# A latent key and value stage, its normalization moved behind the next stage's first products

## The chip, the cores and the metric

The kernel runs on one core of one Trainium2 chip. The metric is the device time of one execution in microseconds. The core has a matrix engine (PE, or TensorE), a vector engine (DVE), a scalar engine (ACT), GpSimd (POOL) and a queue that only issues transfers (SP). Each has its own instruction stream, worked in order; they wait for one another on semaphores. TensorE writes only into the accumulator memory PSUM, whose tiles here are `G` (two banks), `TB` (two banks) and `A` (four banks).

## The reference, cut to what matters

The reference runs two blocks of two layers over 256 tokens of width 1024. The change lies at the head of the last layer. There the stream `x` feeds two things: a latent from which keys and values are made later, and the first dense stage (a SwiGLU feed-forward).

```python
def shared_kv(x, w_down, kv_norm, w_up, cos, sin):
    h = x @ w_down                                        # 256 tokens x (256 + 64)
    c_kv = rms_norm(h[..., :KV_LORA_RANK], kv_norm)       # 256 columns: squares, mean, root, scale
    k_rope = rope(h[..., KV_LORA_RANK:], cos, sin)        # 64 columns: rotation by position
    kv = jnp.einsum('bsc,chd->bshd', c_kv, w_up)          # needs c_kv
    return kv[..., :QK_NOPE_DIM], k_rope, kv[..., QK_NOPE_DIM:]

for i in range(DEPTH):
    if i == N_A:
        k_nope, k_rope, v_shared = shared_kv(x, kv_w_down, kv_norm, kv_w_up, cos, sin)
    x = post_norm(x, 0.5 * swiglu(x, ffn1_w_in[i], ffn1_w_out[i]), ln_g[i, 0], ln_b[i, 0])
    ...   # in this layer: mla_mixer(x, ..., k_nope, k_rope, v_shared, cos, sin)
```

The dense stage needs `x`, not the latent. The keys and values are first used in the attention that follows the dense stage.

## The kernel before, in words

All stages are in one program; `stages()` lists them and `steps` gives each its place in the counts of the semaphores. Tokens lie in two tiles of 128 (`T = 2`). Each engine's block walks through `steps` and emits its share of each stage, so that the order within an engine is the order in which this code is written. Nothing reorders it.

The stages around the change are, by their names in the plan: `ln` (normalizes `x`, on DVE), `tr8` (TensorE turns `x` into `TB`, ACT copies it to `uT` as plain float32), `kvdown` (the latent), `trs8` (TensorE turns `x` again; ACT writes the rounded half `u_hi` at L2109 and DVE the rest `u_lo` at L2676), `ffn` (the dense stage), `ln`, `tr8` and `mla` (queries, keys, values and attention).

`kvdown` before: TensorE multiplies `uT` by `wide`, which holds the latent's weights, into `G`, one bank per token tile (`project`, L1715). ACT squares and sums each tile (L1831). DVE computes mean and epsilon (L2358), POOL the root (L2289), and DVE turns the 64 rotary columns (six linked operations, L2364 to L2369, and a copy at L3039) and scales the 256 others (L3041), for both tiles. TensorE, which had five filling products to do (`keep_clock`, a product of the identity that nobody reads), then turns the result into `TB` (L877), and ACT copies it to `ckvT` and `krT` (L1821).

A dense stage works in 11 units of 256 hidden columns. Its weights arrive by SP in two rings of two slots (`wide`, `down`). Each unit has four pieces of up weights and two of down weights. ACT rounds a piece to `w_hi` (L1904), DVE takes the rest `w_lo` (L2450), and TensorE forms each product from three (high by high, high by low, low by high; `mm3`). A unit is: 48 products into `G`, ACT's silu and DVE's product, four turnings (L1160), ACT's `hidden_hi` (L2034) and DVE's `hidden_lo` (L2616), and, one unit later, 24 products into `A`. The first four pieces are rounded by ACT in `trs8`, ahead of its `u_hi` copies; DVE takes rests 0 and 1 behind the first two `u_lo`, and rests 2 and 3 at the end. In its first unit a dense stage goes tile by tile, and each half of a tile waits for its `u_lo` and each piece for its `w_lo`.

SP issues loads in the order of the stages. A load into `wide` waits until the slot's former content has been used: unit 0's up weights go where the projection weights of the stage before the latent lay, and unit 1's where the latent's weights lie, so they wait for the latent's products.

The `tr8` ahead of `mla` begins on TensorE with `kv_up`: keys and values of half the heads from `ckvT`, read out by ACT (L2077). It runs while DVE still normalizes `x`.

## Time and profile before

| | us |
|---|---|
| median of 3 timed runs (2678.14 to 2679.74) | 2679.31 |
| the profiled execution | 2684.85 |
| its span | 2683.1 |
| PE busy in the span | 2556.5 (95%) |
| DVE busy | 1698.5 (63%) |
| ACT busy | 1307.3 (49%) |
| PE's share of the chain that ended last | 85% |

The span is what the trace covers; times in the rows are counted from its start. The profiled execution is one run, 0.2% above the timed median. PE's granted clock is given as a share of 2.4 GHz: 1.00 is 2.4 GHz, 0.50 is 1.2 GHz. A float32 product shows as two records, one for each pass.

### The profile page before, as it was taken

Reading aid. Unit: us, or ns where it says so; the run is one execution under the profiler, and the core shown is the slowest. Engines: PE = TensorE matmul, PEld = TensorE weight load, DVE = VectorE, ACT = ScalarE, POOL = GpSimd, SP = SyncE. Lnnn points to the kernel's source line nnn. Section 1 sums busy time; section 2 is a strip of 40 time slices with the busy share of each in tenths; the row PEclk is TensorE's granted clock in tenths of the full one; section 3 lists DMA queues with packets and bytes.
Section 4 is the critical chain, followed back from the end, with each engine's and each line's share of the span. In section 5 each row is a group of like instructions: output and inputs, shape, how many; then the busy total and the mean of one; then the engine's idle time right before and its main releaser. Section 6 shows DMA issues by size and latency. Waiting matters only on the chain.

```text
span 2683.1 us, 32068 instructions
## 1 busy us (share of the span) xinstructions
PE 2556.5 (95%) x11924; PEld 2005.1 (75%) x11924; DVE 1698.5 (63%) x1939; ACT 1307.3 (49%) x1663; POOL 74.7 (3%) x91
## 2 busy tenths in 40 slices
PE   6999998998999999999998999989998999999996
PEld 3667884656888888888876888878875887897884
DVE  2456545567999999999986544565554554455555
ACT  1333432326877877878863442444432443443441
POOL 1000001000000000000000000000000000000001
PEclk7999997999999999999999999999999999999998
DMA  8855548736999999999994552345534553426551
GB/s 341 280 173 190 188 168 314 276 111 238 384 357 353 362 358 351 363 343 364 361 323 142 187 196 95 110 154 188 188 118 153 188 188 118 134 76 235 188 172 47
DMA packets 316098, 608.64 MB, mean 227 GB/s; under 512 B 14705, under 2 KB 154001, under 8 KB 309314
## 3 DMA queue, kind: packets, MB, share of 16 engines
q1 hardware_dynamic: 309312, 583.14, 61.2%
q0 software_dynamic: 6384, 22.75, 2.3%
q8 instruction: 79, 1.29, 0.2%
q10 hardware_dynamic: 274, 1.05, 0.1%
q14 instruction: 49, 0.40, 0.0%
HBM read 605.83 MB, written 1.05 MB: 226 GB/s over the span
## 4 chain that ended last, share of the span: by engine, by line
PE 85%; DVE 7%; DMA 3%; ACT 2%; POOL 1%; issue 1%; SPq 0%; ACTq 0%; DVEq 0%
PE G L855 49%; PE A L855 28%; PE TB L855 4%; PE TB L877 1%; DMA down<-in_ada_w 1%; POOL small L2289 1%; DVE w_lo L2450 1%; PE TB L1160 1%; DVE small L2713 1%; DVE u_lo L2676 1%; DVE x_tok L2725 1%; PE TB L1243 1%; DMA down<-in_moe_w_down 1%; DMA wide<-in_ffn_w_in 1%; DVE x_tok L2702 1%
## 5 line engine op out<-in xcount | busy, mean ns | idle before, releaser
L855 PE MATMUL G<-w_hi,u_hi 128*128 128x512 f32 x1584 | 627.5, 396 | 9.3 <-DVE u_lo L2676 7.7
L855 PE MATMUL G<-w_hi,u_lo 128*128 128x512 f32 x1584 | 618.1, 390 | 0.0
L855 PE MATMUL G<-w_lo,u_hi 128*128 128x512 f32 x1584 | 617.8, 390 | 0.0
L2458 DVE TENSOR_TENSOR w_lo<-wide,w_hi 128x1024 fp32r<-128x1024 f32 x352 | 416.3, 1222 | 15.3 <-ACT w_hi L1914 4.3
L1914 ACT ACTIVATE w_hi<-wide 128x1024 fp32r<-128x1024 f32 x352 | 370.9, 1062 | 91.5 <-PE G L855 44.2
L855 PEld LDWEIGHTS G<-w_hi,u_hi 128*128 128x128 f32 x1584 | 297.9, 188 | 72.8 <-DVE w_lo L2450 8.1
L855 PEld LDWEIGHTS G<-w_hi,u_lo 128*128 128x128 f32 x1584 | 297.7, 188 | 64.1
L855 PEld LDWEIGHTS G<-w_lo,u_hi 128*128 128x128 f32 x1584 | 298.2, 188 | 59.8 <-issue 0.2
L855 PE MATMUL A<-w_hi,hidden_hi 128*128 128x512 f32 x792 | 309.6, 391 | 0.0
L855 PE MATMUL A<-w_hi,hidden_lo 128*128 128x512 f32 x792 | 308.5, 390 | 0.0
L855 PE MATMUL A<-w_lo,hidden_hi 128*128 128x512 f32 x792 | 308.2, 389 | 0.0
L2450 DVE TENSOR_TENSOR w_lo<-wide,w_hi 128x1024 fp32r<-128x1024 f32 x220 | 259.7, 1220 | 29.3 <-ACT w_hi L1904 28.6
L1904 ACT ACTIVATE w_hi<-wide 128x1024 fp32r<-128x1024 f32 x220 | 225.1, 1053 | 29.8 <-PE G L855 12.9
L2458 DVE TENSOR_TENSOR w_lo<-down,w_hi 128x1024 fp32r<-128x1024 f32 x176 | 212.8, 1224 | 34.6 <-ACT w_hi L1914 25.1
L2412 DVE TENSOR_TENSOR l_lo<-wide,l_hi 128x1024 fp32r<-128x1024 f32 x96 | 117.5, 1224 | 167.9 <-ACT l_hi L1866 167.9
L1914 ACT ACTIVATE w_hi<-down 128x1024 fp32r<-128x1024 f32 x176 | 184.9, 1063 | 43.3 <-PE G L855 30.7
L2616 DVE TENSOR_TENSOR hidden_lo<-TB,hidden_hi 128x512 fp32r<-128x512 f32 x50 | 34.6, 692 | 262.2 <-ACT hidden_hi L2034 262.2
L1866 ACT ACTIVATE l_hi<-wide 128x1024 fp32r<-128x1024 f32 x96 | 100.5, 1056 | 194.6 <-PE G L855 105.5
L855 PEld LDWEIGHTS A<-w_hi,hidden_lo 128*128 128x128 f32 x792 | 148.7, 188 | 31.2
L855 PEld LDWEIGHTS A<-w_hi,hidden_hi 128*128 128x128 f32 x792 | 148.7, 188 | 30.2
L855 PEld LDWEIGHTS A<-w_lo,hidden_hi 128*128 128x128 f32 x792 | 148.8, 188 | 30.1
L2034 ACT ACTIVATE hidden_hi<-TB 128x512 fp32r<-128x512 f32 x50 | 30.0, 599 | 253.3 <-PE TB L1160 253.3
(336 smaller groups left out, 3297.9 us busy)
## 6 DMA issues: line engine op xcount, KB each, us to landing
down<-in_moe_w_down SPq DMA_DIRECT2D x176, 512.0 KB, 8.2
wide<-in_ffn_w_in SPq DMA_DIRECT2D x88, 1024.0 KB, 7.5
wide<-in_moe_w_gate SPq DMA_DIRECT2D x160, 512.0 KB, 8.2
wide<-in_moe_w_up SPq DMA_DIRECT2D x160, 512.0 KB, 8.9
down<-in_ffn_w_out SPq DMA_DIRECT2D x44, 1024.0 KB, 8.5
down<-in_ada_w SPq DMA_DIRECT2D x40, 1024.0 KB, 6.4
wide<-in_w_in SPq DMA_DIRECT2D x24, 1024.0 KB, 7.6
wide<-in_fox_w_in SPq DMA_DIRECT2D x12, 1024.0 KB, 5.1
```

The source lines that it names most:

```text
L855: return nc.tensor.matmul(o, lhsT, rhs, start=start, stop=stop, skip_group_check=True)
L877: last = nc.tensor.transpose(TB[:, tg % 2, b * P:(b + 1) * P], block_in, ident)
L1160: last = nc.tensor.transpose(TB[:, (n.tg + j) % 2, f * S + t * P:f * S + (t + 1) * P], hid[:, 0, t, tok(f)], ident)
L1243: last = nc.tensor.transpose(TB[:, unit % 2, tok(f)], gated[:, unit % 2, tok(f)], ident)
L1866: nc.scalar.activation(ring[p % depth], wide[w % RW][:, q * 1024:(q + 1) * 1024], ACT.Copy) \
L1904: nc.scalar.activation(to[:, :], raw, ACT.Copy).then_inc(hi_ready, 1)
L1914: nc.scalar.activation(w_hi[at % RING][:, :], raw, ACT.Copy).then_inc(hi_ready, 1)
L2034: nc.scalar.activation(hth[:, :], TB[:, (n.tg + j) % 2, :], ACT.Copy).then_inc(act_ready, 1)
L2412: V.tensor_tensor(l_lo[at][:, :], wide[(n.w + slots[c]) % RW][:, q * 1024:(q + 1) * 1024], l_hi[at][:, :].bitcast(F32), ALU.subtract).then ...
L2450: V.tensor_tensor(w_lo[to][:, :], raw, w_hi[to][:, :].bitcast(F32), ALU.subtract).then_inc(lo_ready, 1)
L2458: V.tensor_tensor(w_lo[at % RING][:, :], raw_piece(n, at)[0], w_hi[at % RING][:, :].bitcast(F32), ALU.subtract).then_inc(lo_ready, 1)
L2616: V.tensor_tensor(htl[:, :], TB[:, (n.tg + j) % 2, :], hth[:, :].bitcast(F32), ALU.subtract) \
```

## The change

The stage `kvdown` keeps only its products and squares. The products go into `A` instead of `G`. ACT rounds the dense stage's first four pieces ahead of the squares. DVE takes all four rests ahead of the `u_lo`. Mean, rotation and scaling become a function `latent` on DVE, which the dense stage calls behind the `hidden_lo` of its first unit. The turning of the result becomes a stage of its own, `kvturn`, between the dense stage's `ln` and the `tr8` ahead of `mla`. The five filling products of `kvdown` go, and of the three at the end of `trs8` one is left. Two new semaphores, `kv_done` and `kv_read`, replace the counts that `G` gave; the later entries of `CLOCK_FILL` move up by one because the plan has one stage more.

```diff
         "router": dict(g=4, act=1, dve=3),
-        "kvdown": dict(g=2, tg=2, w=1, act=2, dve=3, pool=2),
+        "kvdown": dict(w=1, act=2, dve=3, pool=2),
+        "kvturn": dict(tg=2),
...
-        plan += [("tr8", "x"), ("mla", 0), ("trs16", "src"), ("out2", ("mla", 0))] if i else \
+        plan += [("kvturn", 0), ("tr8", "x"), ("mla", 0), ("trs16", "src"), ("out2", ("mla", 0))] if i else \
...
-              27: (4, 6, 0), 29: (0, 0, 1), 32: (4, 0, 0), 35: (4, 0, 0), 38: (4, 5, 0), 40: (0, 0, 3), 48: (3, 0, 2),
-              51: (4, 0, 0)}
+              27: (4, 6, 0), 29: (0, 0, 1), 32: (4, 0, 0), 35: (4, 0, 0), 38: (4, 5, 0), 40: (0, 0, 1), 49: (3, 0, 2),
+              52: (4, 0, 0)}
...
                 elif kind == "kvdown":
-                    fill(kview(I["kv_w_down_2"]), KD, KVLORA + ROPE, (g_done, n.g + 2))
+                    fill(kview(I["kv_w_down_2"]), KD, KVLORA + ROPE, (kv_done, T))
...
                 def down_product(j, c):
                     if j == 0:
                         pe.wait_ge(acc_free, n.free)
+                        if latent:
+                            pe.wait_ge(kv_read, T)
...
                 elif kind == "tr8":
                     if plan[index + 1][0] == "mla":
+                        pe.wait_ge(t_evac, n.tg)
                         kv_up(n, 0)
...
                     wv = slot(n.w, KD, KVLORA + ROPE)
+                    pe.wait_ge(acc_free, n.free)
                     for t in range(T):
-                        project(n.g + t, t, uT, KD, lambda k: wv[:, k, :], KVLORA + ROPE)
-                    pe.wait_ge(acc_free, n.free)
-                    keep_clock(5, A[:, 3, :])
-                    pe.wait_ge(dve_ready, n.dve + 3)
+                        for k in range(KD):
+                            last = mm(A[:, t, 0:KVLORA + ROPE], uT[:, k, tok(t)], wv[:, k, :], k == 0, k == KD - 1)
+                        last.then_inc(kv_done, 1)
+                elif kind == "kvturn":
+                    pe.wait_ge(dve_ready, steps[KV_AT][2].dve + 3)
                     transposes(n.tg, [ckv[:, t, tok(k)] for k in range(2) for t in range(T)])
                     transposes(n.tg + 1, [krd[:, t, :] for t in range(T)])
...
                     if next_kind == "ffn":
-                        for q in range(4):
-                            dense_rounder(m)(0, 0, q)
+                        if before != "kvdown":
+                            for q in range(4):
+                                dense_rounder(m)(0, 0, q)
...
                 elif kind == "kvdown":
+                    for q in range(4):
+                        dense_rounder(steps[index + 2][2])(0, 0, q)
                     for t in range(T):
-                        act.wait_ge(g_done, n.g + t + 1)
-                        sum_squares(n.g + t, t, 0, KVLORA, sg[:, t * KVLORA:(t + 1) * KVLORA], True)
+                        act.wait_ge(kv_done, t + 1)
+                        nc.scalar.activation(sg[:, t * KVLORA:(t + 1) * KVLORA], A[:, t, 0:KVLORA], ACT.Square,
+                                             accum_out=ssq[:, t, 0:1]).then_inc(act_ready, 1)
+                elif kind == "kvturn":
                     evac(n.tg, ckvT)
                     evac(n.tg + 1, krT, S)
...
                         product(c, 1)
                         turned(j, c)
+                        if after_first:
+                            after_first()
                         return
...
+            def latent(n):
+
+                dve.wait_ge(s_attn, 64)
+                for t in range(T):
+                    mean_eps(t, 1, KVLORA, n.act + 1 + t)
+                half = ROPE // 2
+                for t in range(T):
+                    cos = C("cos").rearrange("p (t c) -> p t c", t=T)[:, t, :]
+                    sin = C("sin").rearrange("p (t c) -> p t c", t=T)[:, t, :]
+                    link(rope((krd[:, t, 0:half], krd[:, t, half:ROPE]), A[:, t, KVLORA:KVLORA + half],
+                              A[:, t, KVLORA + half:KVLORA + ROPE], cos, sin, rinv[:, :, :].rearrange("p a b -> p (a b)")))
+                    link(V.tensor_copy(krd[:, t, ROPE:2 * ROPE], krd[:, t, 0:ROPE]))
+                    dve.wait_ge(pool_ready, n.pool + t + 1)
+                    V.scalar_tensor_tensor(out=ckv[:, t, :], in0=A[:, t, 0:KVLORA], scalar=rstd[:, t, 0:1], in1=kvnw,
+                                           op0=ALU.mult, op1=ALU.mult).then_inc(kv_read, 1)
+                dve.wait_ge(kv_read, T)
+                V.tensor_copy(nmax[0:1, 0:1], rstd[0:1, 0, 0:1]).then_inc(dve_ready, 1)
...
                         for i in range(T * groups):
-                            if i == groups:
+                            if i == (0 if before == "kvdown" else groups):
                                 early_rest(index, 0)
+                                if before == "kvdown":
+                                    early_rest(index, 1)
                             lower_half(kind, n, i, groups, before)
-                        early_rest(index, 1)
+                        if before != "kvdown":
+                            early_rest(index, 1)
...
-                elif kind == "kvdown":
-                    dve.wait_ge(s_attn, 64)
-                    for t in range(T):
-                        mean_eps(t, 1, KVLORA, n.act + 1 + t)
...
-                        V.scalar_tensor_tensor(out=ckv[:, t, :], in0=G[:, g % 2, 0:KVLORA], scalar=rstd[:, t, 0:1], in1=kvnw,
-                                               op0=ALU.mult, op1=ALU.mult).then_inc(g_read, 1)
-                    V.tensor_copy(nmax[0:1, 0:1], rstd[0:1, 0, 0:1]).then_inc(dve_ready, 1)
```

On TensorE, around the latent's products (`320` columns wide), before:

```order
L877 MATMUL TB<-con,x_tok 128x128 x8
L855 MATMUL G<-wide,arena 128x320 x16
L855 MATMUL A<-con 128x512 x5
L877 MATMUL TB<-con,arena 128x128 x6
L877 MATMUL TB<-con,x_tok 128x128 x16
L855 MATMUL G<-con 128x512 x3
L855 MATMUL G<-w_hi_59,u_hi 128x512
```

and now:

```order
L882 MATMUL TB<-con,x_tok 128x128 x8
L860 MATMUL A<-wide,arena 128x320 x16
L882 MATMUL TB<-con,x_tok 128x128 x16
L860 MATMUL G<-con 128x512
L860 MATMUL G<-w_hi_59,u_hi 128x512
```

Between the latent's products and the turning of `x` nothing is left, and one filling product stands ahead of the dense stage's first product instead of three. The same place on ACT (the squares write `silu_gate,small`; L1821 copies the turned latent; `w_hi` are the four roundings), before:

```order
L2131 ACTIVATE arena<-TB 128x4x128 x4
L1831 ACTIVATE silu_gate,small<-G 128x256 x2
L1821 ACTIVATE arena<-TB 128x512
L1821 ACTIVATE arena<-TB 128x256
L1904 ACTIVATE w_hi_59<-wide 128x1024
L1904 ACTIVATE w_hi_60<-wide 128x1024
L1904 ACTIVATE w_hi_61<-wide 128x1024
L1904 ACTIVATE w_hi_62<-wide 128x1024
L2109 ACTIVATE u_hi<-TB 128x4x128 x4
L2030 ACT_TABLE_LOAD
L2030 ACTIVATE silu_gate<-G 128x256
```

and now:

```order
L2142 ACTIVATE arena<-TB 128x4x128 x4
L1914 ACTIVATE w_hi_59<-wide 128x1024
L1914 ACTIVATE w_hi_60<-wide 128x1024
L1914 ACTIVATE w_hi_61<-wide 128x1024
L1914 ACTIVATE w_hi_62<-wide 128x1024
L2221 ACTIVATE silu_gate,small<-A 128x256 x2
L2120 ACTIVATE u_hi<-TB 128x4x128 x4
L2040 ACT_TABLE_LOAD
L2040 ACTIVATE silu_gate<-G 128x256
```

The roundings moved in front of the squares, and the two copies of the turned latent are gone from here. On DVE, in the dense stage's first unit, from its last rest of the first pieces on (`hidden` is the product behind silu), before:

```order
L2450 TENSOR_TENSOR w_lo_67<-wide,w_hi_61 128x1024
L2450 TENSOR_TENSOR w_lo_68<-wide,w_hi_62 128x1024
L2612 TENSOR_TENSOR hidden<-silu_gate,G 128x256
L2450 TENSOR_TENSOR w_lo_65<-wide,w_hi_59 128x1024
L2450 TENSOR_TENSOR w_lo_66<-wide,w_hi_60 128x1024
L2612 TENSOR_TENSOR hidden<-silu_gate,G 128x256
L2616 TENSOR_TENSOR hidden_lo<-TB,hidden_hi 128x512
L2450 TENSOR_TENSOR w_lo_67<-wide,w_hi_61 128x1024
L2450 TENSOR_TENSOR w_lo_68<-wide,w_hi_62 128x1024
L2450 TENSOR_TENSOR w_lo_69<-down,w_hi_63 128x1024
```

and now, up to the end of the first tile's rotation:

```order
L2627 TENSOR_TENSOR hidden<-silu_gate,G 128x256
L2631 TENSOR_TENSOR hidden_lo<-TB,hidden_hi 128x512
L2373 TENSOR_SCALAR small<-small 128x1 x2
L2379 TENSOR_TENSOR small<-A,con 128x32
L2380 TENSOR_TENSOR arena<-A,con 128x32
L2381 TENSOR_TENSOR arena<-arena,small 128x32
L2382 TENSOR_TENSOR small<-A,con 128x32
L2383 TENSOR_TENSOR arena<-A,con 128x32
L2384 TENSOR_TENSOR arena<-arena,small 128x32
L2800 COPY arena<-arena 128x64
L2802 SCALAR_TENSOR_TENSOR arena<-A,small,arena 128x256
L2379 TENSOR_TENSOR small<-A,con 128x32
```

The mean, rotation and scaling (18 rows for both tiles, with a last small copy) now stand between `hidden_lo` of unit 0 and the third rest of unit 1. On TensorE, from the dense stage's last products to the products of the queries, before:

```order
L855 MATMUL A<-w_lo_66,hidden_hi 128x512
L855 MATMUL A<-w_hi_60,hidden_lo 128x512
L855 MATMUL G<-arena,wide 128x256 x16
L855 MATMUL G<-wide,arena 128x512 x8
L877 MATMUL TB<-con,x_tok 128x128 x16
L855 MATMUL A<-wide,arena 128x384 x16
```

and now:

```order
L860 MATMUL A<-w_lo_66,hidden_hi 128x512
L860 MATMUL A<-w_hi_60,hidden_lo 128x512
L882 MATMUL TB<-con,arena 128x128 x6
L860 MATMUL G<-arena,wide 128x256 x16
L860 MATMUL G<-wide,arena 128x512 x8
L882 MATMUL TB<-con,x_tok 128x128 x16
L860 MATMUL A<-wide,arena 128x384 x16
```

The six turnings of the latent moved here, ahead of the first keys and values.

## Rows read from the trace of the kernel before

**Rows 1.** Chain that ended last, 2020 to 2100 us: start, length, what

```profile
2036.76 1.30 DVE x_tok L2725
...
2039.93 8.89 PE G L855 x32
...
2048.85 0.48 ACT silu_gate L1831 x2
...
2053.45 0.06 DVE small L3043
...
2053.56 0.67 PE TB L877 x4
...
2055.01 3.89 ACT w_hi L1904 x4
2058.90 0.50 ACT u_hi L2109
...
2060.13 0.14 issue
...
2062.20 14.70 PE G L855 x54
...
2078.48 10.89 PE G L855 x48
```

**Rows 2.** Instructions, 2025 to 2085 us: start, length, what, [idle before <-releaser]

```profile
2027.46 0.58 SPq L715 DMA_DIRECT2D wide<-in_ffn_w_in  x1
...
2049.35 0.15 DVE L2358 TENSOR_SCALAR small<-small 128x1 f32<-128x1 f32 x1 [4.05 <-ACT silu_gate L1831]
...
2055.18 1.10 PE L877 MATMUL TB<-con,x_tok 128*128 128x128 f32 x8 [0.74 <-ACT arena L1821]
...
2059.42 1.29 DVE L2676 TENSOR_TENSOR u_lo<-TB,u_hi 128x512 fp32r<-128x512 f32 x2 [5.92 <-ACT u_hi L2109]
...
2064.96 0.19 PEld L855 LDWEIGHTS G<-con 128*128 128x128 f32 x1 [0.24 <-issue]
```

**Rows 3.** Stretches, PE alone: length, busy (records), granted clock, DMA share, GB/s

```profile
2036.00:2038.00 2.00, 0.31 (x1) 1.00 0.00 0
2038.00:2040.00 2.00, 1.16 (x9) 1.00 0.17 27
...
2056.00:2058.00 2.00, 0.27 (x3) 0.92 1.07 401
...
2064.00:2066.00 2.00, 2.00 (x5) 0.88 0.00 0
412.00:438.00 26.00, 19.86 (x62) 0.51 1.03 396
```

**Rows 4.** Instructions of DVE, 2073 to 2116 us

```profile
2079.14 0.69 DVE L2616 TENSOR_TENSOR hidden_lo<-TB,hidden_hi 128x512 fp32r<-128x512 f32 x1 [1.38 <-ACT hidden_hi L2034]
2080.09 2.36 DVE L2450 TENSOR_TENSOR w_lo<-wide,w_hi 128x1024 fp32r<-128x1024 f32 x2 [0.26 <-ACT w_hi L1904]
```

**Rows 5.** Chain that ended last, 2225 to 2300 us

```profile
2247.07 5.50 PE A L855 x24
2252.57 13.79 PE G L855 x48
```

**Rows 6.** Instructions, 2243 to 2272 us

```profile
2260.47 1.28 DVE L2725 SCALAR_TENSOR_TENSOR x_tok<-x_tok,small,ln_params 128x1024 f32<-128x1024 f32 x1 [0.51 <-POOL small L2289]
```

**Rows 7.** SP's issues, 2040 to 2116 us

```profile
2049.25 0.58 SPq L715 DMA_DIRECT2D wide<-in_ffn_w_in  x1
2049.88 1.09 SPq L718 DMA_DIRECT2D down<-in_ffn_w_out  x1
```

**Rows 8.** Transfers issued 2049.6 to 2050 us and one still issuing: KB, us to landing

```profile
wide<-in_ffn_w_in SPq DMA_DIRECT2D x1, 1024.0 KB, 8.1
down<-in_ffn_w_out SPq DMA_DIRECT2D x1, 1024.0 KB, 10.0
```

**Rows 9.** Instructions of ACT, 2073 to 2116 us

```profile
2072.92 1.06 ACT L1904 ACTIVATE w_hi<-wide 128x1024 fp32r<-128x1024 f32 x1 [1.06 <-PE G L855]
```

More of the change, by code:

```diff
@@ L256, in woven @@
         return None
+    KV_AT = [kind for kind, _ in plan].index("kvdown")
     tied = {woven(i): i for i in range(len(plan)) if woven(i)}
@@ L518, in build @@
         gate_turned = sem("fox_gate_sums_read")
+        kv_done = sem("latent_products_done")
+        kv_squared = sem("latent_squares_read")
+        kv_read = sem("latent_read")
         s_attn = sem("attn_params_loaded")
@@ L1090, in run, with run_dense @@
                 last_down_product()
-            def run_dense(n, second_half):
+            def run_dense(n, second_half, latent):
                 def up_part(j, c, q, t):
@@ L1670, in _ @@
                 elif kind == "ffn":
-                    run_dense(n, second_half)
+                    run_dense(n, second_half, index == KV_AT + 2)
                 elif kind == "moe":
@@ L2605, in run_all, with run_dense @@
                     behind(at)
-            def run_dense(n, tail):
+            def run_dense(n, tail, after_first):
                 piece = resters(n, NU, 0, True)
@@ L2944, in _ @@
                 elif kind == "ffn":
-                    run_dense(n, partial(early_rest, index + 2) if split_in_tail(index) else None)
+                    run_dense(n, partial(early_rest, index + 2) if split_in_tail(index) else None, partial(latent, steps[KV_AT][2]) if index == KV_AT + 2 else None)
                 elif kind == "moe":
@@ L3027, in _ @@
                     V.tensor_scalar(crowded[:, :], gap[:, 0:1], float(P), None, ALU.is_gt).then_inc(dve_ready, 1)
-                elif kind == "kvdown":
-                    dve.wait_ge(s_attn, 64)
-                    for t in range(T):
-                        mean_eps(t, 1, KVLORA, n.act + 1 + t)
-                    half = ROPE // 2
-                    for t in range(T):
-                        g = n.g + t
-                        cos = C("cos").rearrange("p (t c) -> p t c", t=T)[:, t, :]
-                        sin = C("sin").rearrange("p (t c) -> p t c", t=T)[:, t, :]
-                        link(rope((krd[:, t, 0:half], krd[:, t, half:ROPE]), G[:, g % 2, KVLORA:KVLORA + half],
-                                  G[:, g % 2, KVLORA + half:KVLORA + ROPE], cos, sin, rinv[:, :, :].rearrange("p a b -> p (a b)")))
-                        link(V.tensor_copy(krd[:, t, ROPE:2 * ROPE], krd[:, t, 0:ROPE]))
-                        dve.wait_ge(pool_ready, n.pool + t + 1)
-                        V.scalar_tensor_tensor(out=ckv[:, t, :], in0=G[:, g % 2, 0:KVLORA], scalar=rstd[:, t, 0:1], in1=kvnw,
-                                               op0=ALU.mult, op1=ALU.mult).then_inc(g_read, 1)
-                    V.tensor_copy(nmax[0:1, 0:1], rstd[0:1, 0, 0:1]).then_inc(dve_ready, 1)
                 elif kind == "fox":
```

## The prediction

> **What bounds the kernel now.** I read the chain that ended last first, over the 80 us around the latent. The reader is to see that one stage hands over to the next without a gap: TensorE works on the latent's products from 2039.93 for 8.89 us, and from there the chain leaves TensorE [rows 1]. It goes to ACT's last square (2048.85), then to a run of small DVE instructions that ends at 2053.51, then to the turning of the latent (2053.56), then to ACT's four roundings (2055.01, 3.89 us), to the first `u_hi` and `u_lo`, and only at 2062.20 back to TensorE for long. The piece there is 54 records in 14.70 us; a unit of the dense stage is 48 records in 10.89 us [rows 1], so the other six are filling records and the dense products proper start, at their steady pace, at 2076.90 - 10.89 = 2066.01. From the end of the latent's products (2048.82) to that start lie 17.19 us in which no dense product runs. That is the stretch that the change rewrites.
>
> Next I read TensorE's granted clock over the same stretch. It falls within the 2 us from 2056, when TensorE was busy 0.27 of them (0.92 on the mean), and comes back within the 2 us from 2064 (0.88); in the three stretches between it is 0.50 [rows 3]. That makes about 0.3 + 6 + 0.5 = 6.8 us of low clock. So the six filling records ran mostly at 1.2 GHz. Last I read the two places where work is put back: DVE in the dense stage's first units [rows 4], and the head of the attention stage, where the chain is TensorE without a break: the dense stage's last products, then 48 records of keys and values for 13.79 us [rows 5]. There `x` was ready at 2260.47 + 1.28 = 2261.75 [rows 6], 4.6 us before these records end at 2266.36. So TensorE, not the normalization, sets the pace there, and what is put ahead of `kv_up` is paid in full.
>
> **The change, part by part.**
>
> *The dense stage starts earlier.* Now the turning of `x` is next on TensorE after the latent's products, which take `A` at the same length as `G`. `x` is long ready, so it starts at 2048.82. I follow it with durations of the same operations before: four turnings 0.67 [rows 1], to 2049.49; ACT is free by then, since its second square ends at 2048.85 + 0.48 = 2049.33 [rows 1]; `u_hi` 0.50 with 0.02 of issue, to 2050.01; DVE's two `u_lo`, 1.29 as a pair [rows 2], with 0.02, to 2051.32; 0.14 of issue as before the second turnings [rows 1], to 2051.46. The third group of turnings waits for the first `u_lo`, half of the pair earlier, and is through by then; the fourth waits for the second `u_lo` and takes 0.55, half of 1.10 for eight [rows 2], to 2052.01. Then one filling product: two records, each a weight load of 0.19 and 0.24 until the next [rows 2], 0.86 in all, to 2052.87. That is where the dense products start instead of 2066.01: **13.14 us earlier**.
>
> This needs the roundings and rests to be done by then. ACT is free at 2039.9, since the latent's products start on its last copy, and DVE is done with `x` at 2036.76 + 1.30 = 2038.06 [rows 1]. Four roundings take 3.89 [rows 1], to 2043.8. The rests follow at 1.18 each, half of 2.36 [rows 4], to about 2045.9. All of it lies beside TensorE's 8.89 us of latent products, whose first tile asks for its squares only at half time, 2044.4. Their load is issued at 2027.46 [rows 2]; with the 8.1 us that such a second half took [rows 8] it is there at 2035.6. If that cover were gone, the 3.89 us of roundings would come back between squares and `u_hi`.
>
> What bounds this term: with no wait at all between the turnings TensorE would need 2 x 1.10 + 0.86 after 2048.82, a start at 2051.88 and a gain of 14.1. With the last turnings and the fill at half clock 0.55 and 0.86 double, the start slips by 1.4, and the gain is 11.7. I take 13.1, since nearly all durations are of rows at full clock.
>
> *The latent's arithmetic goes to DVE behind `hidden_lo`.* Before it took from 2049.35 [rows 2] to 2053.51 [rows 1], 4.16 us, links and roots included. The first tile's mean, which ran beside the second tile's products, now comes in front, and the last copy waits for the last scaling: I add 0.12 and take 4.28. It starts where `hidden_lo` of unit 0 ends, 2079.14 + 0.69 = 2079.83 [rows 4] in times of before. The next rest (unit 1, third piece) started at 2080.09 after 0.26 of waiting for ACT [rows 4]; now it starts at 2084.11 and ends 1.22 later, at 2085.33. TensorE began unit 1 at 2078.48 and asks for the third piece at half of its 10.89 us [rows 1], at 2083.92. So TensorE waits **1.45 us** with the semaphore's step. Queued behind on DVE are the fourth rest (ready 2086.5, asked for at 2088.1), the two down rests (2087.7 and 2088.9, asked for at 2090.8 and later) and unit 2's first two: none is late, as six rests of 1.18 and a `hidden_lo` of 0.69 make 7.8 us of a unit, in which TensorE's 48 products alone take 10.89. The wait of the first down products for `kv_read` costs nothing: the latent is read at 2084.1 and they come at 2090.8. Bounds: 1.0 if the arithmetic hides some issue time, 2.8 if reading `A` beside TensorE's writes makes the chain a third longer; no row shows that.
>
> *The turning of the latent goes ahead of `kv_up`.* Before, from its start at 2053.56 [rows 1] to TensorE's next work at 2055.18 [rows 2], through ACT's two copies: 1.62 us. Now TensorE waits for the same copies ahead of `kv_up`, on the chain. **1.62 us** more; bounds 1.4, because it follows products without a gap, and 1.9, with the start of a cold `kv_up`.
>
> *The rest.* SP's queue keeps its order; unit 1's weights are released by the same products at the same time, so they do not come earlier while their need does. Their second half is issued at 2049.25, and lands as a transfer of 8.1 us [rows 7, 8], at 2057.35. ACT rounded the first of them at 2072.92, waiting for TensorE [rows 9]; 13.1 earlier is 2059.8. That leaves 2.4 us. Downstream all is shifted alike.
>
> **The sum.** 13.14 - 1.45 - 1.62 = 10.07 us less, ends 11.7 - 2.8 - 1.9 = 7.0 and 14.1 - 1.0 - 1.4 = 11.7. Made against the profiled execution (2684.85, span 2683.1 and 1.75 around it) that is 2674.8; against the timed median of 2679.31, which lies 5.5 us lower, **2669.2**, own range 2667.6 to 2672.3.
>
> **The rivals.**
>
> *A. The clock falls anyway.* The change takes away seven filling products. TensorE has then a gap of about 0.9 us between the second and third turnings and lighter work around it. Before, the clock fell after 2056 and was low for 6.8 us [rows 3]. If it did so at the dense stage's start, 6.8 us of dense work at half rate lose 3.4: 2672.6. Against it: in 2036 to 2040 TensorE was busy 0.31 and 1.16 of 2 us each, and the clock stayed at 1.00 [rows 3]; the new stretch is busier. The Trainium skill (TensorE: Matmul & The Clock Gate, HAM oscillation) says that bursts of products parted by waits bring the low clock back at each wait. The trace bears it out after 2056 and not at 2036.
>
> *B. Unit 1's weights come late.* Unit 2's load waits only for unit 0's last rest; that is now done by 2046, so SP issues 2 MB and 1 MB more right behind, at about 2051. If all six pieces of 1 MB (1.05 MB each) shared the rate seen in 2056 to 2058 (about 0.4 MB per us [rows 3]), unit 1 would land only near 2050 + 16 = 2066, 6 us late, and silu's second tile waits behind these roundings on ACT: 2675. Against it: the second half of unit 1 and the down piece behind it landed at 2057.35 and 2049.88 + 10.0 = 2059.88 [rows 7, 8], in the order of issue, one megabyte after the other. The Trainium skill (DMA: Bandwidth & Descriptors, Queues, rings and completion order) says that each DMA engine takes a ring's descriptors in order; by that rule B does not happen, and the landings agree.
>
> *C. Slower than before.* The clock falls at the turnings and stays low through the dense stage's first units. The mixer shows that it can: 26 us at 0.51 with TensorE busy 19.86 of them [rows 3]. Dense work at half rate loses half of the time, so from 20 us on the gain is gone; 35 us, the first two units at half rate, cost 17: 2686. Against it: a unit is busy throughout, and before the clock came back after two filling products' worth of full work.
>
> *D. More gain.* The two costs are hidden, by slack in ACT or TensorE that the trace does not show: 2679.3 - 13.1 = 2666.2.
>
> *E. The roundings do not get in front*, because some count holds them until the squares: their 3.89 us come behind the squares, less the 0.7 that the first turnings cover: 2672.4. All that they wait for is old at 2040.
>
> **How the numbers follow.** Forecast 0.68, A 0.14, B 0.07, C 0.05, D 0.03, E 0.03. A measurement of this kernel can tell 0.2%, 5.4 us, from no change: below 2673.9 is faster. That holds the forecast, A, D and E: 0.88; I give 0.87. B and stray ends are the same: 0.09. C: 0.04. The range 2666.5 to 2673.8 holds the forecast, A, E and most of its edges, some 0.82.
>
> **What would show it.** In the changed kernel's trace: no small DVE chain and no filling product between the latent's products and the turning of `x`; four roundings and rests inside the latent's products; 4.0 to 4.1 us from the end of these to the dense products; a clock of 1.00 throughout; a wait of TensorE for `w_lo` of about 1.45 us in the middle of unit 1, behind 4.3 us of latent on DVE; 1.6 us between the dense stage's last product and `kv_up`. A low clock after the turnings shows A or C; a rounding of unit 1 that waits for a transfer shows B. It would be wrong if the start comes under 11 us earlier or if a wait stands in the attention stage that was not there.

## The result, and the profile after

| | before | after |
|---|---|---|
| median of 19 runs each, us | 2682.46 (2678.14 to 2685.97) | 2673.93 (2665.74 to 2680.56) |
| the profiled execution, us | 2684.85 | 2675.36 |
| its span, us | 2683.1 | 2673.6 |
| mean granted clock | 0.976 | 0.977 |

The changed kernel takes 0.9968 of the time of the kernel before (95% interval 0.996 to 0.9975): 8.5 us less, from 6.7 to 10.7. It is faster by more than 0.2%. The forecast was 10.07 us less, and 2669.2 us; the measured median lies 0.13 us above the upper end of the range (2673.8).

The chain of waits of the changed kernel over the rewritten stretch (start, length, what) answers to [rows 1, 2]:

```profile
2038.72 8.89 PE A L860 x32
...
2047.63 0.47 ACT silu_gate L2221 x2
2048.11 0.57 ACT u_hi L2120
...
2048.70 0.70 DVE u_lo L2693
...
2049.54 1.16 PE TB L882 x8
2050.70 11.80 PE G L860 x50
...
2064.11 0.61 ACT hidden_hi L2044
...
2069.53 0.14 DVE small L2805
2069.68 1.14 DVE w_lo L2465
...
2070.86 5.78 PE G L860 x24
2076.64 5.45 PE A L860 x24
```

The reader is to see two things. The latent's products end at 2047.61, and behind them stand only the last square, `u_hi`, `u_lo` and the turnings of `x`. The piece of 50 records ends at 2062.50; less 10.89 for its 48 dense products these start at 2051.61, 4.00 us behind the latent's products. Before it was 17.19. Then, from 2064.11 on, the chain leaves TensorE: it goes through `hidden_hi` and the latent's small DVE instructions, which now stand there, to one `w_lo` and back to TensorE at 2070.86. That is unit 1, which waits for its third rest.

Four roundings and their rests lie beside the latent's products (2038.72 to 2047.61), as the instructions of ACT and DVE show (start, length, instruction, and in brackets the idle time before it and what ended it). The second row is DVE's four rests of them, and the last is unit 1's first rounding:

```profile
2038.55 3.89 ACT L1914 ACTIVATE w_hi<-wide 128x1024 fp32r<-128x1024 f32 x4
...
2039.71 4.63 DVE L2465 TENSOR_TENSOR w_lo<-wide,w_hi 128x1024 fp32r<-128x1024 f32 x4 [2.88 <-ACT w_hi L1914]
...
2058.53 1.06 ACT L1914 ACTIVATE w_hi<-wide 128x1024 fp32r<-128x1024 f32 x1 [1.06 <-PE G L860]
```

TensorE's granted clock (stretch, its length, busy time with records, granted clock, DMA share, GB/s) stayed at the upper level, 2.4 GHz, where before it fell to 1.2 GHz [rows 3]:

```profile
2046.00:2048.00 2.00, 2.00 (x12) 1.00 0.00 0
2048.00:2050.00 2.00, 0.93 (x9) 1.00 0.46 151
2050.00:2052.00 2.00, 2.00 (x11) 1.00 1.06 355
```

At the head of the attention stage the chain answers to [rows 5]. Between the dense stage's last products and the keys and values stand the turning of the latent and ACT's two copies:

```profile
2234.33 5.50 PE A L860 x24
2239.82 0.45 PE TB L882 x4
...
2240.29 0.88 ACT arena L1831 x2
...
2241.22 14.05 PE G L860 x48
```

At the end of the attention stage something stands that was not forecast. There the chain of the kernel before went through the landing of the last dense stage's first weights:

```profile
2411.05 0.37 SPq L714
...
2411.46 8.11 DMA wide<-in_ffn_w_in
...
2419.64 1.07 ACT w_hi L1904
```

The changed kernel has the same step, and it is 1.90 us longer:

```profile
2399.97 0.37 SPq L719
...
2400.38 10.01 DMA wide<-in_ffn_w_in
...
2410.47 1.07 ACT w_hi L1914
```

To compare many traces I use one measure of the changed region alone: from DVE's first mean and variance of the `ln` ahead of the latent (2027.46 before, 2026.26 after) to that of the `ln` behind the attention stage, which follows those weights' first products (2425.58 and 2416.40). It is 398.12 us before and 390.14 after.

### The profile page after: what moved, and what is told of

Its sections match the earlier page's. It is cut to its first block, busy times and chain, and to the rows that moved or that the text cites. A ratio compares the mean times of both kernels' runs of the same rounds, so it can differ in the third digit from the quotient of the medians.

```text
span 2673.6 us, 32043 instructions
## 1 busy us (share of the span) xinstructions
PE 2548.7 (95%) x11910; PEld 2002.1 (75%) x11910; DVE 1698.0 (64%) x1939; ACT 1307.2 (49%) x1663; POOL 74.7 (3%) x91
## 3 DMA queue, kind: packets, MB, share of 16 engines
q10 hardware_dynamic: 274, 1.05, 0.1%
HBM read 605.83 MB, written 1.05 MB: 227 GB/s over the span
## 4 chain that ended last, share of the span: by engine, by line
PE 85%; DVE 7%; DMA 3%; ACT 2%; POOL 1%; issue 1%; SPq 0%; ACTq 0%; DVEq 0%
PE G L860 49%; PE A L860 29%; PE TB L860 4%; DMA down<-in_ada_w 1%; PE TB L882 1%; POOL small L2304 1%; DVE w_lo L2465 1%; PE TB L1167 1%; DVE small L2730 1%; DVE u_lo L2693 1%; DVE x_tok L2742 1%; DMA wide<-in_ffn_w_in 1%; PE TB L1250 1%; DVE x_tok L2719 1%; DMA down<-in_moe_w_down 0%
```

## The experiments

**The changed kernel again, without an edit.**

> The changed kernel once more, unchanged. Theory 1 (the three local terms are fixed and the rest of the difference is the granted clock in other stages, which varies by itself): its trace shows the same 4.0 us from the latent's products to the dense products, the same wait of 1.6 to 1.7 us in unit 1 and the same 1.6 to 1.7 us ahead of the keys and values, while the stretches of low clock outside the changed stages lie elsewhere or have another length than in the first profile; its time is 7 to 11 us under the kernel before. Rival theory 2 (the change itself brings low clock into later stages): the same new low stretch near 2420 us, in the second dense stage, comes again at the same place, and the gain stays near 8.5 us.

Measured: 2674.7 us (2669.14 to 2677.66, 12 runs), 0.9973 (0.9964 to 0.9983) of the kernel before, whose median beside these runs is 6.8 us higher, just under the 7 to 11 expected. The start is 4.0 us again, unit 1 takes 12.54 us, and the turning with its copies takes 1.40 us with 14.05 us of products behind it, so all three local readings come again. The region takes 389.43 us. The landing takes 9.36 us. A low clock near 2420 is there again, for 3.4 us from 2424.7.

**The kernel before again, without an edit.**

> The kernel before once more, unchanged, for its trace. Theory 1: the 17.2 us between the latent's products and the dense products come again within 0.3 us, the other stages' low clock lies elsewhere than in the first profile, and the span moves with the sum of low clock, by some 2 to 6 us. Theory 2: its low stretches lie at the same places as in the first profile, and none lies near 2420 us.

Measured, one run: 2675.79 us, 9.06 us less than the first profiled execution of the same kernel. The region takes 399.00 us, where the first took 398.12. So two executions of one kernel differ by 9 us, and none of it comes from the region that the change rewrites. The stretches ahead of it make the difference: the one up to the first `ln` and four of those from one `ln` to the next are 1.4 to 2.5 us shorter, and the mean granted clock is 0.982 against 0.976. The landing takes 8.22 us. The start comes 17.9 us behind the latent's products (2067.91 - 10.89 - 2039.08), 0.75 us later than in the first trace and not within the 0.3 expected: the same 6.8 us of low clock begin 10.3 us behind these products instead of 8.9, and take in more of the dense work. Theory 1 stands on the place of the difference; the clock near 2420 is taken up again below.

**The latent later on DVE.** Its arithmetic stands behind the third and fourth rest of unit 1.

```diff
                         turned(j, c)
-                        if after_first:
-                            after_first()
                         return
                     piece(j, c, 2)
                     piece(j, c, 3)
+                    if j == 1 and after_first:
+                        after_first()
```

> The changed kernel with the latent's arithmetic on DVE one place later: behind the third and fourth rest of unit 1 instead of ahead of them. Theory 1 (the wait in unit 1 is the DVE chain standing ahead of the third rest, and nothing else): the wait of 1.66 us goes, unit 1's 48 products take 10.9 us again instead of 12.55, nothing new is late (the rests for the down products come about 1.4 us ahead of their need), and the time falls by 1.7 us, which the timing can hardly tell from nothing. Rival: the wait moves to the down products of unit 0 or to the turning of unit 1, which the later latent then holds up, and unit 1 as a whole stays as long.

Measured: 2670.64 us (6 runs), 0.996 (0.9945 to 0.9975). The chain of waits goes through unit 1 without leaving TensorE:

```profile
2059.93 10.93 PE G L860 x48
2070.87 5.44 PE A L860 x24
```

So the 48 products take 10.93 us instead of 12.55, and the region takes 387.85 us. The wait was the latent's place on DVE. There is no low clock near 2420 here.

**The roundings back behind the squares**, as in the kernel before, and their rests on DVE back behind the `u_lo`; the other parts of the change stay. The part on ACT:

```diff
                     if next_kind == "ffn":
-                        if before != "kvdown":
-                            for q in range(4):
-                                dense_rounder(m)(0, 0, q)
+                        for q in range(4):
+                            dense_rounder(m)(0, 0, q)
...
                 elif kind == "kvdown":
-                    for q in range(4):
-                        dense_rounder(steps[index + 2][2])(0, 0, q)
```

> The changed kernel with the second part of the change undone: the dense stage's first four pieces are rounded behind the latent's squares again, ahead of the u_hi copies, and their rests lie as before. Theory 1: the roundings' 3.89 us come back between the squares and the first u_hi, less the 0.7 us that the first turnings cover, so that the dense products start 7 us and not 4.0 us after the latent's products; 3 us slower than the changed kernel, or a little more if the clock falls while TensorE waits. Rival: the roundings are not the path here, since the rests of DVE or TensorE's turnings last as long; then the start slips by under 1 us.

Measured: 2678.3 us (12 runs), 0.9984 (0.9973 to 0.9995). The chain of waits:

```profile
2038.78 10.59 PE A L860 x32
...
2050.70 2.93 ACT w_hi L1914 x3
2053.64 0.49 ACT u_hi L2119
...
2055.06 1.94 PE TB L882 x8
2057.00 13.07 PE G L860 x50
```

TensorE's clock behind the latent's products:

```profile
2050.00:2052.00 2.00, 0.22 (x3) 1.00 0.67 180
2052.00:2054.00 2.00, 0.00 (x0) 0.69 1.08 372
2054.00:2056.00 2.00, 0.94 (x5) 0.50 1.10 355
2056.00:2058.00 2.00, 2.00 (x8) 0.50 1.10 391
```

The start comes 9.8 us behind the latent's products (2070.07 - 10.89 - 2049.37), 5.8 us later than in the changed kernel, where about 3 were expected. The roundings are back on the chain, 2.93 us and the first one ahead of them. And TensorE, which stands still meanwhile, loses the upper clock: eight turnings take 1.94 us instead of 1.16, and the 50 records 13.07 instead of 11.80. The low clock's share of the 5.8 us is these 2.05 us. No `w_lo` stands in this part of the chain, so the rests' place on DVE cost nothing. So the roundings in front pay twice in this trace. By the medians this kernel is 3.6 us slower than the changed one measured beside it (2674.7), with intervals that overlap: that every execution pays twice is not shown. The latent's products took 10.59 us instead of 8.89 here, with the clock low from 2039.1, as in a trace below (no filling product) whose edit lies behind that place; I do not count these 1.7 us.

**TensorE's fetch of instructions.** The traces named a cause for the late landing. In the changed kernel a 16 KB transfer of an instruction queue (q8) lies in the stretch behind the issue of the weights; this is the view of the DMA queues from 2400.4 to 2404 (queue, packets, MB, share of 16 engines):

```profile
q1 hardware_dynamic: 849, 0.87, 72.4%
q8 instruction: 1, 0.02, 4.0%
```

In the kernel before it lay ahead of that issue, alone; this is the same view from 2408.9 to 2411.4:

```profile
DMA packets 1, 0.02 MB, mean 7 GB/s; under 512 B 0, under 2 KB 0, under 8 KB 0
...
q8 instruction: 1, 0.02, 2.3%
```

Between two q8 transfers lie, outside the long dense stretches, mostly 110 to 145 recorded weight loads of TensorE and as many products. The Trainium skill (Runtime: NRT & Kernel Launch, Instruction fetch mechanics) says that a sequencer fetches its instructions through a DMA queue of its own, in blocks of 16 KiB, or 256 instructions, and that the cost is mostly hidden. The size agrees; whether it is hidden here was the question. The change took away seven filling products, each two loads and two products, so 28 instructions of TensorE ahead of this point (a float32 product has two passes). The next experiment puts 28 back at a place where TensorE idles, and nothing else.

```diff
                     for t in range(T):
                         keep_clock(fill[t], G[:, 1, :])
+                        if index == KV_AT - 1 and t:
+                            keep_clock(7, G[:, 1, :], 32)
                         pe.wait_ge(src_ready, n.src - T + t + 1)
```

> The changed kernel with seven more filling products, 32 columns wide, in the last idle stretch of TensorE ahead of the latent's products (1.79 us before the last turning of x), so that TensorE's program has as many instructions again ahead of the attention stage as in the kernel before, which filled seven times more. In both traces of before the first 2 MB of in_ffn_w_in of the last dense stage took 8.1 and 8.2 us from the second issue to the landing, in all four traces with the change 9.4 to 10.0. In these a 16 KB transfer of the instruction queue starts 0.6 to 1.3 us behind that issue and takes 1.5 to 2.3 us; in the traces of before one starts 2.1 us ahead of it and is through. Theory: TensorE's instruction fetch lies in front of the weights on one of the DMA engines and delays the landing. It expects the fetch about 2 us ahead of the issue again, the landing at 8.1 to 8.3 us, and the time 1.2 to 1.9 us under the changed kernel's, some 2672.5. Rival: the landing is late for another reason (the weights' queue, the earlier start of the whole stage): it stays at 9.3 to 10 us wherever the fetch lies, and the time stays at about 2674. The seven narrow products take about 1.6 us, so the turning of x behind them should be no more than 0.2 us later.

Measured: 2670.9 us (5 runs), 0.9966 (0.9952 to 0.9979). The chain has

```profile
2395.24 0.37 SPq L719
...
2395.66 8.09 DMA wide<-in_ffn_w_in
```

and the queues from 2393.2 to 2395.6, ahead of that issue, show

```profile
q8 instruction: 1, 0.02, 3.3%
```

The fetch is ahead of the issue again, the landing is back at 8.09 us, and the rival falls: neither the queue of the weights nor the earlier start of the stage is other than in the changed kernel. So the cost of a fetch was not hidden there. The turning of `x` is no later: the latent's products start 12.45 us behind the region's first mark, as against 12.46. The region takes 389.82 us, in which a low clock in the latent's products (10.58 us instead of 8.89) hides the gain. The ratio alone could not show it, since 1.2 to 1.9 us are less than its interval. The same in all twelve traces, with the start of the fetch and the landing counted from the second issue:

| kernel | fetch starts, us | landing, us |
|---|---|---|
| before; before again; roundings alone | -2.09; -2.10; -2.05 | 8.11; 8.22; 7.93 |
| seven or eight narrow products put back: alone; with both moves; and without the filling product | -2.04; -2.04; -2.08 | 8.09; 8.10; 8.12 |
| after; after again | 0.83; 0.63 | 10.01; 9.36 |
| latent later; roundings back | 1.25; 1.05 | 9.38; 9.57 |
| later and early; no fill | 0.58; 2.01 | 8.86; 9.49 |

No trace stands between the two groups: 7.9 to 8.2 us with the fetch ahead, 8.9 to 10.0 with the fetch inside.

**The latent later on DVE, and turned between the last down products of the two tiles.** The second edit, beside the one shown above:

```diff
...
+                        if turn_latent and t == 0:
+                            pe.wait_ge(t_evac, n.tg + NU + 1)
+                            turn_latent()
...
+                    def turn_latent(tg):
+                        pe.wait_ge(dve_ready, steps[KV_AT][2].dve + 3)
+                        transposes(tg, [ckv[:, t, tok(k)] for k in range(2) for t in range(T)])
+                        transposes(tg + 1, [krd[:, t, :] for t in range(T)])
...
                 elif kind == "kvturn":
-                    pe.wait_ge(dve_ready, steps[KV_AT][2].dve + 3)
-                    transposes(n.tg, [ckv[:, t, tok(k)] for k in range(2) for t in range(T)])
-                    transposes(n.tg + 1, [krd[:, t, :] for t in range(T)])
+                    pass
```

> The changed kernel with two moves for the two costs that the prediction named: the latent's arithmetic on DVE stands behind the third and fourth rest of the dense stage's unit 1, and TensorE turns the latent between the last down products of the first tile and those of the second, so that ACT's two copies lie beside these. Theory: the wait in unit 1 (1.66 us) is gone, and of the 1.62 us ahead of the keys and values only the turnings themselves are left, 0.45 to 0.9 us: together 2.4 to 2.9 us less than the changed kernel, some 2671.3. Rival: the copies of the turned latent are late, or ACT takes them behind its other work, so that the keys and values still wait; then only the 1.66 us are back, some 2672.3. The late landing of the last dense stage's first weights should be there as in the changed kernel, 9.3 to 10 us, since TensorE's instructions ahead of it are as many.

Measured: 2669.5 us (4 runs), 0.9957 (0.9942 to 0.9972); the region takes 386.35 us. The chain at the head of the attention stage:

```profile
2229.55 2.77 PE A L860 x12
2232.32 0.66 PE TB L882 x6
2232.98 2.74 PE A L860 x12
2235.72 13.79 PE G L860 x48
```

Only the turnings themselves are left, 0.66 us instead of 1.66: the copies lie beside the second tile's products. The landing took 8.86 us, a little under what was expected.

**Both moves, with the narrow filling products.**

> The two moves (latent later on DVE, turned between the last down products) together with the seven narrow filling products that give TensorE's program its old count of instructions ahead of the attention stage. If the three costs are independent and the fetch is what delays the weights, 2.4 to 2.9 and 1.2 to 1.9 us add up: 3.6 to 4.8 us under the changed kernel, some 2669.8, and 12 to 14 us under the kernel before. If the fetch is not the cause, the time is that of the two moves alone, some 2671.3.

Measured: 2667.12 us (5 runs), 0.9951 (0.9937 to 0.9964). The region takes 385.60 us, 4.5 us less than in the changed kernel (3.8 less than in its second trace). The three local costs, 1.66, 1.0 and 1.9 us (1.3 by the second trace's landing), add up to 4.6 and 3.9: they are independent, as far as these traces tell, and the sum lies within what was expected.

**No filling product between the turnings and the dense products.**

```diff
-              27: (4, 6, 0), 29: (0, 0, 1), 32: (4, 0, 0), 35: (4, 0, 0), 38: (4, 5, 0), 40: (0, 0, 1), 49: (3, 0, 2),
+              27: (4, 6, 0), 29: (0, 0, 1), 32: (4, 0, 0), 35: (4, 0, 0), 38: (4, 5, 0), 40: (0, 0, 0), 49: (3, 0, 2),
```

> The changed kernel without the one filling product (two records, 0.86 us) that is left between the turnings and the dense products. Prediction's theory (the clock holds, since the gap is short): the dense products start 0.86 us earlier, 3.15 us behind the latent's products instead of 4.01, with the granted clock at 1.00 there. Rival A: without it the clock falls at the dense stage's start, as it did in the run whose roundings stood behind the squares (6.8 us low, 3.4 us or less lost there).

Measured, one run: 2668.48 us. TensorE's clock over the start of the dense products, which lies at 2045.14:

```profile
2042.00:2044.00 2.00, 0.93 (x10) 1.00 0.28 72
2044.00:2046.00 2.00, 2.00 (x13) 1.00 1.05 366
2046.00:2048.00 2.00, 2.00 (x11) 1.00 1.09 368
```

They start 3.09 us behind the latent's products instead of 4.00, and the clock holds: the filling product that the change left was 0.9 us of cost. The region is no shorter (390.41 us), because the clock was low for 3.4 us from 2031.9, ahead of the edit, and the latent's products took 10.59 us there.

**All of it: both moves, eight narrow products, no filling product.**

> The two moves of the latent and the narrow filling products, and in addition no filling product between the turnings and the dense products (0.86 us; an eighth narrow one in its place keeps TensorE's count). Theory, all four independent: the dense products start 3.1 us behind the latent's products, no wait in unit 1, 0.66 us of turning, the first weights of the last dense stage landed 8.1 us after their issue; 0.9 us under the kernel with the three alone (2667.1), some 2666.3, and 13 to 15 us under the kernel before. Rival: what is measured so far hangs on the clock alone, and the stretches that are not touched decide: then the time lies anywhere from 2664 to 2671, while the four local readings still hold; if one of these does not hold, the costs are not independent.

Measured: 2668.94 us (2664.52 to 2671.55, 6 runs), 0.9957 (0.9943 to 0.9971). All four local readings hold: a start 3.09 us behind the latent's products, 10.93 us in unit 1, 0.66 us of turning, a landing of 8.12 us. The region takes 384.81 us, the least of all. In time it cannot be told from the kernel without this last edit (0.9951); both beat the kernel before by more than the change does, by their medians and by their regions.

**One part of the change alone: the roundings and rests in front, in the kernel before.**

```diff
...
                 elif kind == "kvdown":
+                    for q in range(4):
+                        dense_rounder(steps[index + 2][2])(0, 0, q)
                     for t in range(T):
                         act.wait_ge(g_done, n.g + t + 1)
...
                 elif kind == "kvdown":
                     dve.wait_ge(s_attn, 64)
+                    early_rest(index + 1, 0)
+                    early_rest(index + 1, 1)
...
```

The lines left out take roundings and rests from their old places.

> The kernel before with one part of the change alone: ACT's four roundings, and their rests on DVE, ahead of the latent's squares; rotation, norm and turning stay where they were. Theory: 3.89 us of roundings leave the chain, but the first turnings of x, 0.67 us, come in their place, so some 3.0 us less between the latent's products and the dense products: 14 to 15 us instead of 17.2 to 17.9. The granted clock falls there as before, since TensorE still waits for the latent's arithmetic. Rival: the chain of the latent hides the roundings whatever their place, and the start stays at 17 to 18 us; or the shorter wait keeps the clock up, and the start comes at 12 us.

Measured, one run: 2677.23 us. The start comes 16.0 us behind the latent's products (2068.51 - 10.89 - 2041.61), so this part alone brings 1.2 to 1.9 us instead of 3; the region takes 396.78 us, 1.3 and 2.2 less than in the two traces of before. The instructions of ACT and DVE show why:

```profile
2032.56 2.95 ACT L1904 ACTIVATE w_hi<-wide 128x1024 fp32r<-128x1024 f32 x3
2041.73 1.06 ACT L1904 ACTIVATE w_hi<-wide 128x1024 fp32r<-128x1024 f32 x1 [6.22 <-PE G L855]
...
2042.82 1.23 DVE L2453 TENSOR_TENSOR w_lo<-wide,w_hi 128x1024 fp32r<-128x1024 f32 x1 [5.57 <-ACT w_hi L1904]
2043.96 0.21 DVE L2361 TENSOR_SCALAR small<-small 128x1 f32<-128x1 f32 x2
```

Three roundings run at once; the fourth waits for `g_done`, the count of all products into `G`, and in the kernel before the latent's products are in it. So it stands behind them, with squares and the latent's DVE work behind it. In the changed kernel the latent goes to `A` and has a count of its own, `kv_done`. What reads like a change of names is what frees the fourth rounding.

**Theory 2, the low clock near 2420.** A stretch of low clock at the head of the last dense stage (2419 to 2431) stands in the traces of after, after again, roundings back, later and early, all three, and roundings alone. It is absent in both traces of before and in those of latent later, fetch back, no fill, and all without filling. Roundings alone has the latent where the kernel before had it. It is not at one place: in after and roundings back it begins 3 to 5 us behind the end of the region, and that dense stage takes 186.9 us as without it; in the four others it begins 13 to 14 us behind, and the stage takes 188.5 to 188.6. So in the first profile of the changed kernel it cost nothing. It stands in five of nine traces with the change and in one of three without: that the change brings it is not shown, and not excluded either. The same holds for the low clock in the latent's products, 1.7 us, which stands in three of the nine (roundings back, fetch back, no fill) and in none of the three without the change; the two traces of the changed kernel itself do not have it.

## Why the prediction was right or wrong, point by point

*The dense stage's start: right.* Forecast 13.14 us earlier, measured 17.19 - 4.00 = 13.19 between the two first profiled executions, and 13.9 against the second trace of before, which took 17.9. Its pieces hold too: roundings and rests inside the latent's products, a clock of 1.00. Rival E would have come true for one rounding of the four if the latent's products had stayed in `G`: there the fourth is held, as the part alone showed.

*The latent ahead of unit 1's rest: right, and 0.21 us dearer.* Forecast 1.45, measured 12.55 - 10.89 = 1.66. The DVE work took what was said, 4.3 us. TensorE's wait alone is shorter than forecast, 12.55 - 5.45 - 5.78 = 1.32 us. What was left out is the restart: the 24 products behind the wait take 5.78 us where 24 others take 5.45. Moving the latent gave it all back.

*The turning ahead of the keys and values: right.* Forecast 1.62, measured 2241.22 - 2239.82 = 1.40 and 0.26 in the 48 products behind it (14.05 against 13.79), 1.66 in all; 1.0 of it could be hidden. The wait itself lies at the lower bound of its term, and the slower products behind it make up for that, so the close agreement is in part luck.

*"Downstream all is shifted alike": wrong.* This is the step of the mechanism that failed: a term was put at nothing. The landing of the last dense stage's first weights costs 1.2 to 1.9 us more in the changed kernel, since TensorE's fetch fell between them. The text named a new wait in the attention stage as a sign of error; this one is at its end, an old wait that grew. With it the sum is 13.19 - 1.66 - 1.66 - 1.9 = 8.0 us for the two first traces, whose regions differ by 7.98. With both traces of each kernel the start gives 13.6 and the landing 1.5, and the sum is 8.8; the regions differ by 8.8 on the mean, and the medians by 8.5.

*The base: wrong.* The sum was taken off the median of the three runs shown, 2679.31. The median of 19 is 2682.46, 3.15 us more. Of the 4.7 us by which the forecast missed, 3.15 come from there and the rest from the landing and the two small overruns. It was a mistake to lean on the three. Off the profiled execution the same sum gave 2674.8, and the changed kernel's gave 2675.36; that this is so close is luck, since the second profiled execution of before took 2675.79 us, off which the sum gives 2665.7.

*The range: too narrow.* Its ends came from the terms of the sum and the prices of the rivals. The spread from run to run was left out, though the profiled execution, 5.5 us above the median of three, showed it. The changed kernel's own runs spread over 15 us.

*The rivals.* A and C fell: the clock stays up in both traces of the changed kernel, and without its filling product too. What A would cost shows where TensorE is made to stand still, in the kernel with the roundings back: 2.05 us of the 3.4 that the text put on it. B fell: unit 1's rounding at 2058.53 waited for TensorE, and the loads issued from 2047.63 on landed in the order of issue, the second half of unit 1's first megabytes at 2056.00 and that of unit 2's at 2064.58. The Trainium skill's rule that a ring's descriptors are taken in order (DMA: Bandwidth & Descriptors, Queues, rings and completion order) agrees with that. D fell: both costs were paid.

## What to carry to other kernels

When instructions are taken out of or put into an engine's program, its later fetches of instructions move. Here one that fell among weights for which ACT was waiting delayed them by 0.6 to 2.1 us, so look at the instruction queue around each transfer that stands on the chain, and shift it with cheap instructions in idle time. A part of a stage can only move ahead of another if the counts that it waits for do not include that other: read the semaphores of the moved step, not its place in the code. Take a change's sum off a median of many runs, or give the range the spread that the few runs and the profiled execution already show.

## What the runs showed of the hardware

An instruction fetch of 16 KB lasted 0.9 to 1.3 us where nothing else ran, and 1.2 to 2.3 us among weights, in the twelve traces at this place; there the landing was 0.6 to 2.1 us longer. The Trainium skill (DMA: Bandwidth & Descriptors, Queues, rings and completion order) says that a DMA engine serves the rings that have work for it in turn, packet by packet; that fits a fetch which shares one engine with the weights, but which engine it was no trace shows.

SP's issues were longer with more loads outstanding. Over the dense stages' weights in the first traces of both kernels, an issue with at most two earlier loads still on their way took 0.37 to 1.62 us, one with three 0.96 to 2.92, and one with four 2.97 to 4.22. Here are three of the changed kernel from 2047 (start, length, instruction):

```profile
2048.04 0.58 SPq L720 DMA_DIRECT2D wide<-in_ffn_w_in  x1
...
2050.84 4.22 SPq L720 DMA_DIRECT2D wide<-in_ffn_w_in  x1
2055.10 3.58 SPq L723 DMA_DIRECT2D down<-in_ffn_w_out  x1
```

Issues of the same two kinds took 0.58 and 1.09 us before [rows 7], and the first of these rows took 0.58 as well. Six issues begin between 2047.63 and 2055.10 here; the two long ones are the last two. The chain of waits does not go through SP in this place.

Two executions of the same kernel, each on one core, differed by 9.06 us with the same work in the same order; the stretches of low clock in the other stages lay differently. What sets them no run here shows.
